# The sample's mixing, gate and norm products of a hybrid decoder layer: placed in small bursts behind prompt products, its last scaling on GpSimd

### What does this kernel compute?

```python
u = rmsnorm(h, g_norm);  z = u @ w_in                      # 1024 -> 5 * 1024
v = a_val * sigmoid(a_glu);  v = causal_dwconv31(v)
v = silu(layernorm(v)) * silu(a_gate)
xb = causal_dwconv4(b_x);  yb = rglru(xb) * silu(b_gate)
h = h + concat([v, yb]) @ w_out                            # "mixed", 2048 -> 1024
h = h + (p @ w_pe) * sigmoid(h @ w_pg)                     # "embed", 256 and 1024 -> 1024
y = rmsnorm(h, g_final)                                    # "norm"
# x_prompt (8, 2048, 1024), x_sample (128, 1, 1024); the sample goes through the same layer
# from given states; outputs are both y and the new states
```

### Which lines change?

The sample's mixing products are issued 16 at a time, one output chunk behind each of the eight embedding steps of s = 2. Its gate products are issued two chunks at a time behind `mixed(3, 4)` to `mixed(3, 7)`, those of `w_pe` behind the first embedding step of s = 3, and its output sum behind the last one. All write to the eighth bank. The channel statistics go one chunk later, and the operations of ScalarE and VectorE that use these results follow them to later places. The last two multiplications of the sample's output run on GpSimd, and its store is issued behind that of prompt chunk 27.

```diff
-            def mixed_s():
-                pe.wait_ge(v_smp, V_S["mB"])
-                ps = bank(("ms",))
-                for m in range(8):
-                    for k, kc in enumerate(KORD):
-                        i = pe.matmul(ps[:, m * NS:(m + 1) * NS], lhsT=wo(kc, m), rhs=mixS[:, kc, :], start=(k == 0), stop=(k == 15))
-                i.then_inc(e_smp, 1)
+            def mixed_s(m):
+                if m == 0:
+                    pe.wait_ge(v_smp, V_S["mB"])
+                for k, kc in enumerate(KORD):
+                    i = pe.matmul(psM[:, M_MS + m * NS:M_MS + (m + 1) * NS], lhsT=wo(kc, m), rhs=mixS[:, kc, :], start=(k == 0), stop=(k == 15))
+                if m == 7:
+                    i.then_inc(e_smp, 1)
+
+            def gate_es(m):
+                if m == 0:
+                    pe.wait_ge(a_smp, A_S["h16"])
+                for kc in range(8):
+                    i = pe.matmul(psM[:, M_PG + m * NS:M_PG + (m + 1) * NS], lhsT=wpg(kc, m), rhs=h16s[:, kc, :],
+                                  start=(kc == 0), stop=(kc == 7))
+                if m == 7:
+                    i.then_inc(e_smp, 1)
 
             def embed_s():
-                pe.wait_ge(a_smp, A_S["h16"])
-                ps = bank(("pgs",))
-                for m in range(8):
-                    for kc in range(8):
-                        i = pe.matmul(ps[:, m * NS:(m + 1) * NS], lhsT=wpg(kc, m), rhs=h16s[:, kc, :],
-                                      start=(kc == 0), stop=(kc == 7))
-                i.then_inc(e_smp, 1)
-                ps = bank(("pes",))
                 for m in range(8):
                     for kc in range(2):
-                        i = pe.matmul(ps[:, m * NS:(m + 1) * NS], lhsT=wpe_sb[:, kc, m * 128:(m + 1) * 128], rhs=pTs[:, kc, :],
+                        i = pe.matmul(psM[:, M_PE + m * NS:M_PE + (m + 1) * NS], lhsT=wpe_sb[:, kc, m * 128:(m + 1) * 128], rhs=pTs[:, kc, :],
                                       start=(kc == 0), stop=(kc == 1))
                 i.then_inc(e_smp, 1)
 
             def y_stat_s():
                 pe.wait_ge(v_smp, V_S["yr"])
-                ps = bank(("yss",))
-                pe.matmul(ps[:, 0:NS], lhsT=ones32[:], rhs=ysum[:], start=True, stop=True).then_inc(e_smp, 1)
+                pe.matmul(psM[:, M_YS:M_YS + NS], lhsT=ones32[:], rhs=ysum[:], start=True, stop=True).then_inc(e_smp, 1)
...
-                    if (s, m) == (1, 6):
+                    if (s, m) == (1, 7):
                         sample_stats()
-                    if (s, m) == (3, 0):
-                        mixed_s()
-                    if (s, m) == (3, 3):
-                        embed_s()
-                    if (s, m) == (3, 6):
-                        y_stat_s()
+                    if s == 3 and m >= 4:
+                        gate_es(2 * m - 8)
+                        gate_es(2 * m - 7)
                     if s > 0 and m == 1:
                         for k in range(8):
                             embed(s - 1, k)
+                            if s == 3:
+                                mixed_s(k)
                     if s > 0 and m == 3:
                         y_stat(s - 1)
             for m in range(8):
                 embed(3, m)
+                if m == 0:
+                    embed_s()
+            y_stat_s()
             y_stat(3)
...
@@ scalar
-                act.wait_ge(a_lny, s + 1 + (s == 3))
+                act.wait_ge(a_lny, s + 1)
...
-                    if (s, m) == (1, 7):
+                    if (s, m) == (2, 0):
...
-                    if (s, m) == (3, 1):
+                    if (s, m) == (3, 3):
...
-                    if (s, m) == (3, 4):
-                        act.wait_ge(e_smp, E_S["pg"])
-                        act.activation(out=thps[:], in_=s8(bank_of[("pgs",)][:, 0:128]), func=AF.Tanh, scale=0.5).then_inc(a_smp, 1)
...
-                    if (s, m) == (3, 5):
-                        act.wait_ge(v_smp, V_S["h2"])
-                        act.activation(out=sqs[:], in_=xs[:], func=AF.Square).then_inc(a_smp, 1)
-                    if (s, m) == (3, 7):
-                        act.wait_ge(e_smp, E_S["ys"])
-                        ps = bank_of[("yss",)]
-                        act.activation(out=ps[:, 0:NS], in_=ps[:, 0:NS], func=AF.Ln, scale=1.0 / D, bias=EPS).then_inc(a_smp, 1)
-                        act.wait_ge(a_smp, A_S["lny"])
-                        act.activation(out=rbys[:], in_=ps[:, 0:NS], func=AF.Exp, scale=-0.5).then_inc(a_smp, 1)
             for k in range(8):
                 tanh_pg(3, k)
                 if k > 0:
                     square_y(3, k - 1)
-            act.activation(out=ms[:, 2, :], in_=rbys[:], func=AF.Ln).then_inc(a_lny, 1)
+                if k == 2:
+                    act.wait_ge(e_smp, E_S["pe"])
+                    act.activation(out=thps[:], in_=s8(psM[:, M_PG:M_PG + 128]), func=AF.Tanh, scale=0.5).then_inc(a_smp, 1)
+                if k == 4:
+                    act.wait_ge(v_smp, V_S["h2"])
+                    act.activation(out=sqs[:], in_=xs[:], func=AF.Square).then_inc(a_smp, 1)
+            act.wait_ge(e_smp, E_S["ys"])
+            act.activation(out=psM[:, M_YS:M_YS + NS], in_=psM[:, M_YS:M_YS + NS], func=AF.Ln, scale=1.0 / D, bias=EPS).then_inc(a_smp, 1)
             square_y(3, 7)
             root_y(3)
+            act.wait_ge(a_smp, A_S["lny"])
+            act.activation(out=rbys[:], in_=psM[:, M_YS:M_YS + NS], func=AF.Exp, scale=-0.5).then_inc(a_smp, 1)
...
@@ vector
-                    if (s, m) == (3, 0):
+                    if (s, m) == (3, 2):
                         dve.wait_ge(e_smp, E_S["m"])
-                        dve.tensor_tensor(out=xs[:], in0=s8(bank_of[("ms",)][:, 0:128]), in1=xs[:], op=ALU.add).then_inc(v_smp, 1)
+                        dve.tensor_tensor(out=xs[:], in0=s8(psM[:, M_MS:M_MS + 128]), in1=xs[:], op=ALU.add).then_inc(v_smp, 1)
...
-                    if (s, m) == (1, 7):
+                    if (s, m) == (2, 0):
...
-                    if (s, m) == (3, 4):
-                        dve.wait_ge(a_smp, A_S["thp"])
-                        dve.wait_ge(e_smp, E_S["pe"])
-                        dve.scalar_tensor_tensor(out=thps[:], in0=thps[:], scalar=1.0, in1=s8(bank_of[("pes",)][:, 0:128]), op0=ALU.add,
-                                                 op1=ALU.mult).then_inc(v_smp, 1)
-                        dve.wait_ge(v_smp, V_S["pp"])
-                        dve.scalar_tensor_tensor(out=xs[:], in0=thps[:], scalar=0.5, in1=xs[:], op0=ALU.mult, op1=ALU.add).then_inc(v_smp, 1)
-                    if (s, m) == (3, 5):
-                        dve.wait_ge(a_smp, A_S["sqy"])
-                        dve.tensor_reduce(out=ysum[:], in_=over_c(sqs), axis=mybir.AxisListType.X, op=ALU.add).then_inc(v_smp, 1)
-                    if (s, m) == (3, 7):
-                        dve.wait_ge(a_smp, A_S["rby"])
-                        dve.tensor_tensor(out=xs[:], in0=xs[:], in1=bcs(rbys[:]), op=ALU.mult).then_inc(v_smp, 1)
-                        dve.wait_ge(v_smp, V_S["y1"])
-                        dve.tensor_tensor(out=xs[:], in0=xs[:], in1=bc(gfc), op=ALU.mult).then_inc(v_smp, 1)
             for k in range(8):
                 embed(3, k)
                 if k > 1:
                     y_add(3, k - 1)
+                if k == 3:
+                    dve.wait_ge(a_smp, A_S["thp"])
+                    dve.scalar_tensor_tensor(out=thps[:], in0=thps[:], scalar=1.0, in1=s8(psM[:, M_PE:M_PE + 128]), op0=ALU.add,
+                                             op1=ALU.mult).then_inc(v_smp, 1)
+                    dve.wait_ge(v_smp, V_S["pp"])
+                    dve.scalar_tensor_tensor(out=xs[:], in0=thps[:], scalar=0.5, in1=xs[:], op0=ALU.mult, op1=ALU.add).then_inc(v_smp, 1)
+                if k == 5:
+                    dve.wait_ge(a_smp, A_S["sqy"])
+                    dve.tensor_reduce(out=ysum[:], in_=over_c(sqs), axis=mybir.AxisListType.X, op=ALU.add).then_inc(v_smp, 1)
             for m in range(8):
                 norm_y(3, m)
...
@@ gpsimd
             load_pT(3)
+            pool.wait_ge(a_smp, A_S["rby"])
+            pool.tensor_tensor(out=xs[:], in0=xs[:], in1=bcs(rbys[:]), op=ALU.mult).then_inc(p_smp, 1)
+            pool.wait_ge(p_smp, P_S["y1"])
+            pool.tensor_tensor(out=xs[:], in0=xs[:], in1=bc(gfc), op=ALU.mult).then_inc(p_smp, 1)
...
@@ sync
+                if n == 27:
+                    sp.wait_ge(p_smp, P_S["y2"])
+                    sp.dma_start(out=yT_s, in_=flat(xs)).then_inc(d_out, 16)
                 if n == 16:
                     sp.wait_ge(v_smp, V_S["h"])
                     sp.dma_start(out=nh_s, in_=flat(hs)).then_inc(d_out, 16)
-            sp.wait_ge(v_smp, V_S["y2"])
-            sp.dma_start(out=yT_s, in_=flat(xs)).then_inc(d_out, 16)
             sp.wait_ge(d_shift, 32)
```

(10 more changed lines are left out.)

### What did one profiled run look like?

The page is one execution under the profiler, slowest core; times in us unless marked ns, Lnnn a source line. Parts: engine busy times, 40 slices in busy tenths (PEclk is TensorE's granted clock), DMA queues, the critical chain, the costliest instruction groups (busy, mean ns, idle before and its releaser), DMA issues.

```text
span 624.0 us, 11423 instructions; the slowest of 8 cores (617.9 to 624.0 us)
## 1 busy us (share of the span) xinstructions
PE 572.8 (92%) x3174; PEld 277.3 (44%) x3174; DVE 421.9 (68%) x642; ACT 382.8 (61%) x683; POOL 282.2 (45%) x297
## 2 busy tenths in 40 slices
PE   3779999999999999999797879999999999899891
PEld 1224455455555555545353434444444444445340
DVE  0467478888788788888988868462575475273584
ACT  4477387777787777688878899922343444242351
POOL 1237657778797886882223899663100000000000
PEclk9889999999999999999899989999999999799895
DMA  7961953645556274445634979999511512920303
GB/s 172 258 219 15 176 98 58 108 74 86 91 93 97 42 129 81 69 84 87 105 64 74 164 126 169 151 202 252 176 18 68 169 18 43 256 70 1 139 2 139
DMA packets 55245, 69.31 MB, mean 111 GB/s; under 512 B 7984, under 2 KB 33968, under 8 KB 54144
## 3 DMA queue, kind: packets, MB, share of 16 engines
q0 software_dynamic: 23712, 29.93, 32.4%
q1 hardware_dynamic: 31184, 38.52, 23.0%
q10 hardware_dynamic: 288, 0.13, 0.1%
HBM read 81.30 MB, written 10.83 MB: 148 GB/s over the span
## 4 chain that ended last, share of the span: by engine, by line
PE 76%; DVE 7%; ACT 5%; DMA 5%; issue 5%; DVEq 0%; ACTq 0%; POOL 0%; SPq 0%; POOLq 0%
PE psg L437 28%; PE psg L540 8%; PE psg L504 7%; PE psg L529 7%; PE psg L527 7%; PE psg L473 5%; DMA xf<-xT_p 3%; PE psg L544 2%; PE psg L462 2%; PE psg L612 2%; PE psg L614 2%; DVE hb L1079 2%; PE psg L482 1%; DMA ring<-w_in 1%; PE psg L484 1%
## 5 line engine op out<-in xcount | busy, mean ns | idle before, releaser
L437 PE MATMUL psg<-uT,ring 128*128 128x512 bf16 x896 | 206.7, 381 | 0.4 <-DVE vch L997 0.4
L437 PEld LDWEIGHTS psg<-uT,ring 128*128 128x128 bf16 x896 | 86.8, 98 | 103.9 <-issue 3.2
L529 PE MATMUL psg<-mixB,cvb 128*128 128x512 bf16 x256 | 63.6, 393 | 0.0
L504 PE MATMUL psg<-uT,ring 128*128 128x512 bf16 x256 | 57.7, 387 | 5.1 <-DVE ret L1050 4.1
L1307 POOL TENSOR_TENSOR asq<-aa 128x512 f32<-128x512 f32 x32 | 33.7, 1052 | 51.6 <-ACT aa L761 51.4
L1056 DVE TENSOR_TENSOR hb<-psg,hb 128x512 f32<-128x512 f32 x32 | 22.0, 687 | 49.9 <-PE psg L527 45.4
L797 ACT ACTIVATE mixB<-hb 128x512 bf16<-128x512 f32 x24 | 15.1, 629 | 66.0 <-DVE hb L1056 66.0
L1283 POOL TENSOR_SCALAR xb<-bxt,cst_sb 128x512 f32<-128x512 bf16 x24 | 35.2, 1465 | 36.5 <-DVE xb L1033 33.9
L736 ACT ACTIVATE th<-psg 128x512 f32<-128x512 f32 x32 | 19.1, 597 | 40.2 <-PE psg L437 34.4
L1288 POOL TENSOR_SCALAR cv<-bxt,cst_sb 128x512 f32<-128x512 bf16 x23 | 42.0, 1825 | 0.0
L504 PEld LDWEIGHTS psg<-uT,ring 128*128 128x128 bf16 x256 | 25.1, 99 | 36.7 <-issue 8.4
(11 more groups left out here) (222 smaller groups left out, 1181.2 us busy)
## 6 DMA issues: line engine op xcount, KB each, us to landing
ring<-w_in POOLq DMA_DIRECT2D x40, 256.0 KB, 6.7
T<-taps POOLq DMA_DIRECT2D x32, 320.0 KB, 4.6
xf<-xT_p SPq DMA_DIRECT2D x8, 1024.0 KB, 13.4
hb<-xT_p SPq DMA_DIRECT2D x32, 256.0 KB, 10.6
yT_p<-hb SPq DMA_DIRECT2D x32, 256.0 KB, 2.4
vI<-vch SPq DMA_DIRECT2D x64, 64.0 KB, 2.5
cvb<-cvb SPq DMA_DIRECT2D x56, 64.0 KB, 3.8
cvb<-w_out POOLq DMA_DIRECT2D x12, 256.0 KB, 5.4
```

The lines of the kernel that those rows point to most:

```text
L437: i = pe.matmul(ps[:], lhsT=w[:, kc * 128:(kc + 1) * 128], rhs=uT[:, kc, nt * TN:(nt + 1) * TN], start=(kc == 0), stop=(kc == 7))
L504: i = pe.matmul(ps[:], lhsT=slot_of(p)[:, kc * 128:(kc + 1) * 128], rhs=uT[:, kc, nt * TN:(nt + 1) * TN], start=(kc == 0), stop=(kc == 7))
L529: i = pe.matmul(ps[:], lhsT=wo(kc, m), rhs=mixB[:, kc - 8, s * TN:(s + 1) * TN], start=(k == 0), stop=(k == 15))
```

### How fast was the old version?

| | |
|---|---|
| time, median of 3 runs | 625.12 us (623.86 to 625.56) |
| profiled execution: its own time | 625.53 us |
| its span, slowest core | 624.0 us (cores 617.9 to 624.0) |
| TensorE (PE) busy | 572.8 us, 92% |
| VectorE (DVE) busy | 421.9 us, 68% |
| ScalarE (ACT) busy | 382.8 us, 61% |
| GpSimd (POOL) busy | 282.2 us, 45%, nearly none after 500 us |
| one embedding step of the prompt (L540, L544) in the chain of waits | 1.73 + 0.43 = 2.16 us |

### What was predicted before the run?

The prediction took TensorE to bound the kernel where the change acts, VectorE the closing stage. Waits 4.4 + clock 4.2 + scaling and store 0.3 - closing stage 1.0 = 7.9 us gained; likeliest 617.5 us, range 615.3 to 620.3.

### What happened to the run time?

New time over old: 0.9849, so faster.

| | before | after |
|---|---|---|
| time, median | 625.12 us | 616.42 us |
| ratio of the times | | 0.9849 (95% interval 0.9825 to 0.9873) |
| profiled execution: its own time | 625.53 us | 616.53 us |
| its span, slowest core (cores) | 624.0 us (617.9 to 624.0) | 615.0 us (610.3 to 615.0) |

What follows compares the result with a forecast made beforehand.

Steps and rivals of the forecast that it cites:

- three waits on VectorE: Where TensorE bounds: waits for channel sums (0.9 us), mixed rows (1.6 us), output sum (1.9 us) go; 4.4 us gained.
- The clock losses: Behind the waits for mixed rows (2.45 us) and output sum (1.8 us), lost clock comes back; 4.2 us gained.
- the waits bring the clock down, not the small products: Assumption about TensorE's clock at the mixed rows and output sum, from which both losses, 4.2 us, should go.
- The 80 small products at full clock: Small products around 569 us before the change, no wait ahead, clock 1.00; cited beside the assumption that waits lower it.
- Slower by the bursts themselves (634 us): Bursts of 16 behind embedding steps halve the clock; eight steps take 17 us more, about 634 us; chance of slower 0.03.
- VectorE's operations in the closing stage: Two embedding operations and the reduction move to the closing stage, where VectorE sets the pace; about 1.0 us added.
- GpSimd's scaling and the earlier store: Behind the last prompt store, scaling on GpSimd and storing the sample earlier give back about 0.3 us.
- a little kept back for clock lost elsewhere: Some of the clock may be lost again elsewhere, so the likeliest time was put at 617.5 us.

### Why was the prediction right about the time and wrong about the clock?

The main cause: where TensorE bounds the kernel, the sample's small products (16 columns, against the 512 of the prompt's wide ones) no longer make it wait, and ahead of the prompt's products no stretch without wide products is left that brings its clock down. By the traces of all 8 cores, the waits and what hangs on them gave 5.3 us and the clock 2.6 us on the mean core (4.2 us on the slowest); the kernel went from 625.12 to 616.42 us. With the mixing in one block behind its wait and the output sum put back to where they were, the kernel took 621.22 us (the kernel before took 624.63 us beside it), and 5.4 of the 8.5 us that the change gave between the prompt's first norm statistic and its last came back.

- **TensorE bounds this part of the kernel, and its three waits on VectorE go: forecast 4.4 us, measured 5.3.** Nothing is left of them on any core. The channel sums gave 1.14 us, the mixing 1.75 us, the output sum 2.4 us, each 0.15 to 0.5 us above its idle time (0.9, 1.6 and 1.9 us). The 1.75 us is an estimate: with the mixing's wait alone put back, the stretch was 1.64 us longer for an idle time of 1.48, and the wait before the change was 0.12 us longer than that. With the output sum the small product behind the wait left the stretch too; the rest of the excess was not taken apart.
- **The clock losses go as well: forecast 4.2 us, measured 4.2 us on the slowest core, 2.6 us on the mean of the cores.** At the mixing block every core had one, 1.8 us in the mean and 2.5 us on the slowest; behind the output sum four of eight had 1.69 us, the slowest among them. On the slowest core the clock fell inside the block already and stayed at 0.51 for the 5.0 us behind it. The forecast took its rows from this core, which had the largest loss of the eight; there its size was right.
- **The step that failed: "the waits bring the clock down, not the small products".** The small products do it too, and the mixing's wait did not do it alone. With the mixing's wait of 1.5 us put back and only 16 products behind it, the clock stayed at 1.00 on all 8 cores. With the block of 128 products (3.2 us) in a place without a wait it fell on two of 8. With both it fell on all 8 and cost 1.6 us in the mean. A wait of 4.9 us with 16 products, and a block of 240 products (6.2 us) without a wait, each brought it down on all 8 (one execution each). So by these runs it is the stretch without wide products that counts, whether a wait or small products fill it. The traces show that small products issued back to back, for which the profile has TensorE busy throughout, do not reliably keep the clock up. The Trainium skill, "TensorE: Matmul & The Clock Gate", section "What's actually happening", has it that the clock follows how busy the array has been lately, and that it has two levels. The traces agree (1.00, and 0.51 over the 5.0 us behind the block before the change).
- **The 80 small products at full clock were read as proof that small products do no harm.** They took 2.0 us; the block of the mixing takes 3.2 us at full clock. The form of bursts is worth less than the place: with one block in a place without a wait the ratio to the kernel before was 0.9857, against 0.9849 with the bursts (the intervals overlap), with 1.7 us lost on two cores of eight.
- **Slower by the bursts themselves (634 us) did not come.** Through the 20.50 us with eight bursts of 0.41 us the clock was 1.00, and the eight embedding steps were longer by the bursts alone.
- **VectorE's operations in the closing stage: forecast 1.0 us on the path, measured 0.6 at most.** With them moved out again, and 0.40 us of the sample's `w_pe` products with them, the closing stage was 20.54 us instead of 21.11. Before the change VectorE had gaps of 0.3 to 0.5 us between the prompt's operations there; in the changed kernel the sample's operations fill such gaps. Against the kernel before, the stage is even 0.17 us shorter (21.28 to 21.11) although the 0.40 us of products moved into it, so 0.6 us better where 1.0 us worse was forecast. The forecast had no term for what gave this: with the sample's products, sum, logarithm and exponential back in their old places, but the eighth bank and GpSimd's scaling kept, the stage was 0.74 us shorter than before the change (20.54 against 21.28). Half of it (0.37 us) is TensorE's wait for one of the prompt's seven banks at the start of the stage, which is gone; the sample's scaling on VectorE delayed nothing there. What gave the other half was not traced, and neither bank nor scaling was put back alone.
- **0.3 us from GpSimd's scaling and the earlier store: not seen.** From the last statistic to the end it takes 14.23 us before and 14.29 after in the mean, and the cores of one execution differ by about 1 us.
- **The sum: forecast 7.9 us and 617.5 us (617.2 by the sum, and a little kept back for clock lost elsewhere, which none was), measured 8.7 us and 616.42 us.** From 7.9 us, the waits add 0.9, the closing stage adds 1.6 and the store takes 0.3: 10.1 us on the slowest core of the trace, whose clock term was as forecast, and 8.5 us on the mean core, whose clock term was 1.6 us smaller. The time lies between; that the slowest core is not the same one in every execution would explain it, but was not shown. That the sum came so near is in part luck: by the mean core, 0.9 and 1.6 us too little were nearly made up by 0.3 and 1.6 us too much. And the wrong belief about the clock cost nothing here, because the change removes waits and block together.

What stays open: why a clock loss behind the same output sum hits one core and not another. Before the change it hit four cores of eight behind a wait of 1.9 us, the same four that had lost most at the mixing block (2.4 to 2.5 us, against 1.0 to 1.3 on the others); with the sum alone put back it hit none, with both parts put back one, behind 1.8 us. Between the first and the last statistic the kernel before was still 3.0 us longer on the mean core than the one with both parts put back. By the traces 1.14 us of it are the channel sums, 0.9 us clock losses that were larger or on more cores, 0.2 us waits that were each a tenth longer, and 0.74 us the closing stage. Whether the eighth bank has a part in the clock losses, one execution in the trace cannot settle.

### What carries over to other kernels?

Look for the small products among the wide ones: give each a place where its operands have long been ready, and cut it so that neither the wait nor the block is long. Price a wait on the bounding engine at its idle time, the small work behind it and the clock loss behind the whole stretch; a busy row of small products is part of that stretch. Compare stage by stage on all cores, by the starts of the same instructions: here that gave hundredths of a microsecond where the times scattered by 2 us.

### What did the runs show of the hardware?

- Small products do not reliably hold the clock: 128 products of 128x16 back to back, 3.2 us, left it at 1.00 on six of 8 cores and were followed by a loss on two (on the slowest, 0.60 over 4.3 us); 240 of them (6.2 us) brought a loss on all 8.
- A wait of 1.5 to 1.9 us with at most 16 small products behind it cost clock on 5 of 32 cores (four executions); a wait of 1.5 or 1.6 us with the block of 128 products behind it, or a wait of 4.9 us, on 32 of 32.
- A clock loss cost between 1.0 and 2.9 us on one core, by the lengths of the stages. The mean was 1.5 to 1.8 us with wait and block together (three kernels), 2.3 us with 6.2 us of small products, 2.6 us with the wait of 4.9 us.
- A product with 16 columns takes 25.3 ns from start to start at full clock and 26.7 ns at the lower level, so the lower clock costs it 5%. The eight wide products behind a small one took 1.89 us at full clock and 3.57 us at the lower level. The Trainium skill, "TensorE: Matmul & The Clock Gate", section "Wait — 56ns, not 53.3ns?", gives about 25 ns as the floor from start to start. The traces agree (25.3 ns).
